# w2 in 16 KB rows per partition, with the up and gate products evacuated in permuted order

## The diff under test

The hidden units of an expert are dealt to partitions in another order. Before, hidden unit 128 f + p was in partition p of column group f; after, it is unit 4 p + f. So w2's two halves each become one row of 16 KB per partition (two neighbouring rows of w2), at a pitch of 32 KB. To match, the two evacuations of the up and gate products read PSUM with a stride of four elements (2 KB banks of 512, taken as 128 by 4) and write `a1` and `a3` contiguously, so that `turn` still takes 128 neighbouring columns.

```diff
-        w2_v = e_w2.rearrange("l e (h c p) n -> p (l e) h c n", h=2, p=P)
+        w2_v = e_w2.rearrange("l e (p h c) n -> p (l e) h c n", h=2, p=P)
...
             def a_up(n_):
                 a.wait_ge(slot_free, used(n_, 2))
                 a.wait_ge(e_hT, n_ + 1)
-                A.activation(a1, psb[0][:, :], cp).then_inc(e_a1, 1)
+                A.activation(v3(a1, P), psb[0][:, :].rearrange("p (q f) -> p f q", f=EC), cp).then_inc(e_a1, 1)
...
             def v_up(n_, q):
                 v.wait_ge(slot_free, used(n_, 4))
                 v.wait_ge(e_hT, n_ + 1)
-                V.tensor_scalar(a3, psb[1][:, :], g_slot[:, q:q + 1], None, ALU.mult).then_inc(e_a3, 1)
+                V.tensor_scalar(v3(a3, P), psb[1][:, :].rearrange("p (q f) -> p f q", f=EC), g_slot[:, q:q + 1], None,
+                                ALU.mult).then_inc(e_a3, 1)
```

## The computation

```python
def hierarchical_moe(xn, rg_w, rg_b, re_w, re_b, w1, w3, w2):
    ...
    expert_id = g_idx * EXPERTS_PER_GROUP + e_idx
    gate = jnp.sum(jax.nn.one_hot(expert_id, N_EXPERTS, dtype=f32) * e_w[..., None], axis=1)
    h = jax.nn.silu(jnp.einsum('td,edf->tef', t, w1)) * jnp.einsum('td,edf->tef', t, w3)
    h = h * gate[:, :, None].astype(h.dtype)
    y = jnp.einsum('tef,efd->td', h, w2)
```

## The kernel as it stood

| | |
|---|---|
| median of 3 runs | 1506.79 us (1506.26 to 1512.43) |
| profiled execution | 1511.94 us, span 1510.2 us |
| TensorE busy | 1402.8 us (93%) |
| VectorE, ScalarE busy | 556.5 us (37%), 378.3 us (25%) |
| chain that ended last | TensorE 55%, DMA 21% (all of it experts' weights) |
| expert transfers | 198 of 2048 KB (132 into `ring`, 66 into `reg_e`), 22.5 and 23.6 us from issue to landing |
| mean granted TensorE clock | 0.980 |

### Its profile

How to read it: one execution, slowest core, us unless ns; L and a number is a source line. 1 busy time by engine, 2 the same in 40 slices (tenths; PEclk the granted TensorE clock), 3 DMA queues, 4 the chain that set the end, 5 groups by cost and what they waited for, 6 DMA issues and landing times.

```text
span 1510.2 us, 20813 instructions
## 1 busy us (share of the span) xinstructions
PE 1402.8 (93%) x8310; PEld 803.5 (53%) x8310; DVE 556.5 (37%) x1056; ACT 378.3 (25%) x655; POOL 220.7 (15%) x205
## 2 busy tenths in 40 slices
PE   6999989989889599999999999999999999999996
PEld 5874778877568435445435434434444354344343
DVE  4898611441640533223223232332232231322325
ACT  3210148646345511111111021021011111210212
POOL 2000075557477300000000000000000000000000
PEclk9999999999899799999999999999999999999998
DMA  8433343334236489999999999999999999999993
GB/s 202 166 112 111 140 167 112 112 112 167 103 121 278 196 364 425 426 424 428 427 424 427 428 426 424 427 427 426 426 427 428 424 428 427 426 425 428 427 425 133
DMA packets 80682, 484.19 MB, mean 321 GB/s; under 512 B 17393, under 2 KB 17474, under 8 KB 46210
## 3 DMA queue, kind: packets, MB, share of 16 engines
q1 hardware_dynamic: 79842, 481.28, 78.0%
q10 hardware_dynamic: 672, 2.10, 0.4%
q0 software_dynamic: 128, 0.26, 0.1%
HBM read 481.53 MB, written 2.10 MB: 320 GB/s over the span
## 4 chain that ended last, share of the span: by engine, by line
PE 55%; DMA 21%; DVE 4%; ACT 3%; issue 1%; POOL 0%; POOLq 0%; DVEq 0%; ACTq 0%
PE ps L1764 22%; DMA ring<-in_expert_w_dram 21%; PE ps L1782 9%; PE ps L1436 9%; PE ps L1742 6%; PE ps L1772 3%; PE ps L1793 2%; PE ps L1794 1%; DVE reg_e L1112 1%; PE ps L1754 1%; DVE reg_e L1108 1%; ACT reg_t L811 1%; DVE reg_e L1097 0%; ACT reg_e L718 0%; PE ps L1692 0%
## 5 line engine op out<-in xcount | busy, mean ns | idle before, releaser
L1764 PE MATMUL ps<-ring,reg_y 128*64 128x512 f32 x1056 | 240.1, 598 | 31.7 <-DMA ring<-in_expert_w_dram 31.7
L1764 PE MATMUL ps<-reg_e,reg_y 128*64 128x512 f32 x1056 | 234.7, 593 | 0.8 <-DVE reg_y L1297 0.8
L1782 PE MATMUL ps<-ring,reg_y 128*64 128x512 f32 x1056 | 233.5, 595 | 0.8 <-DVE reg_y L1312 0.8
L531 POOL TENSOR_TENSOR w_lo<-ring,w_hi 128x512 fp32r<-128x512 f32 x144 | 185.9, 1315 | 107.0 <-ACT w_hi L597 104.9
L1318 DVE TENSOR_TENSOR y_lo_t<-ps,y_hi_t 64x512 fp32r<-64x512 f32 x132 | 90.9, 689 | 213.0 <-ACT y_hi_t L840 211.6
L1764 PEld LDWEIGHTS ps<-ring,reg_y 128*64 128x64 f32 x1056 | 70.5, 136 | 183.4 <-issue 128.8
L840 ACT ACTIVATE y_hi_t<-ps 64x512 fp32r<-64x512 f32 x132 | 78.1, 591 | 335.0 <-PE ps L1782 332.6
L1764 PEld LDWEIGHTS ps<-reg_e,reg_y 128*64 128x64 f32 x1056 | 74.6, 137 | 154.8 <-issue 143.2
L1782 PEld LDWEIGHTS ps<-ring,reg_y 128*64 128x64 f32 x1056 | 72.8, 137 | 134.7 <-issue 132.1
L1327 DVE TENSOR_TENSOR reg_x<-ps,reg_x 128x512 f32<-128x512 f32 x136 | 87.4, 684 | 122.5 <-PE ps L1794 122.5
L1308 DVE TENSOR_SCALAR reg_y<-ps,lamv 128x512 f32<-128x512 f32 x33 | 24.8, 751 | 256.5 <-PE ps L1764 256.5
(11 more groups left out here) (363 smaller groups left out, 1591.4 us busy)
## 6 DMA issues: line engine op xcount, KB each, us to landing
ring<-in_expert_w_dram SPq DMA_DIRECT2D x132, 2048.0 KB, 22.5
reg_e<-in_expert_w_dram SPq DMA_DIRECT2D x66, 2048.0 KB, 23.6
ring<-in_w_in_dram SPq DMA_DIRECT2D x20, 2048.0 KB, 8.1
ring<-in_w_out_dram SPq DMA_DIRECT2D x8, 2048.0 KB, 7.9
reg_x<-in_x_dram SPq DMA_DIRECT2D x4, 1024.0 KB, 9.3
out_dram<-reg_x SPq DMA_DIRECT2D x4, 512.0 KB, 2.7
reg_e<-in_ssm_w_glu_dram ACTq DMA_DIRECT2D x1, 1024.0 KB, 10.8
reg_d<-in_final_norm_g_dram ACTq DMA_DIRECT2D x1, 1024.0 KB, 4.7
```

Source lines behind the costliest of these rows:

```text
L531: G.tensor_tensor(w_lo[:, i % BUFS, :], unit(u % SLOTS_A)[:, c, :], w_hi[:, i % BUFS, :], ALU.subtract).then_inc(row_lo, 1)
L1764: last = M(psb[m][64 * i:64 * i + 64, :], xeT[:, cc, 64 * q:64 * q + 64], unit(s)[:, c, :], start=cc < 2, stop=cc >= DC - 2)
L1782: last = M(psb[3 + i // 2][64 * (i % 2):64 * (i % 2) + 64, :], hT[:, 2 * half + f, :], unit2(s)[:, f, 512 * i:512 * i + 512], start=half = ...
```

## Forecast, written ahead of the run

Weight transfers were taken to bound the experts' stage; w2's rows would lose 0 to 6 us or gain at most 2 or 3, strided evacuations nothing until the last experts: 1508 us, 8 times in 10 between 1501 and 1516.

## Timing with the edit

About level: a run takes 0.25% less time than it did.

The kernel became a little faster: 1505.39 us, median of 20 runs (1503.87 to 1507.15), against 1508.01 us of the kernel before in the same session (20 runs, 1506.26 to 1512.89). The ratio is 0.9975, with a 95% interval of 0.9967 to 0.9984. The profiled execution took 1505.6 us, span 1503.8 us.

The account below looks back on a forecast made before the run.

Parts of the forecast that it names:

- What bounds the stage: About 560 to 1470 us: transfers set the pace, DMA share 1.01 at 426 to 427 GB/s, TensorE idle 2.5 to 5 us in 100.
- That 8 KB rows are no slower: Experts' transfers: w2's 8 KB rows pass at 432 GB/s, w1's and w3's 16 KB rows at 424 and 421.
- a loss of 0 to 6 us: w2's 66 transfers, 138 MB: 320 us at 432 GB/s, 326 us at 424; nothing to gain beyond 2 or 3 us.
- the share of 1.03: DMA share in w2's window, 999.2 to 1009.1 us: a hint that window edges make part of the rate difference.
- That the strided evacuations cost nothing: Up and gate evacuations: even doubled from 0.75 us, 0.75 us lost per expert pair hides under transfer waits until the last experts.
- forecast of no measurable change: Whole program: 1508 us; chances 0.17 faster by over 0.5%, 0.63 within 0.5%, 0.20 slower by over 0.5%.

## Looking back

### Why the prediction of no change was wrong

**The main cause.** w2 moves faster in rows of 16 KB than in rows of 8 KB, and the experts' stage waits for its transfers, so that time shows. Each row is one packet, one piece that a DMA engine moves. A packet of 8 KB takes 314 ns and one of 16 KB 614.9 ns, so 13 ns of packet time fall away for each 16 KB of w2. The experts' stage, from its first product with w1 to its last wait for a transfer of w3, fell from 913.03 to 908.42 us. With w2 in 8 KB rows again, within the same 32 KB of each partition as in the changed kernel and with strided evacuations, the stage took 913.10 us and the ratio to the kernel before was 0.9999. With 16 KB rows in another order of addresses the stage took 908.41 us, and with all weights in 8 KB rows 922.96 us.

**What bounds the stage: right.** The prediction said that from 560 us on the transfers set the pace, since the DMA engines' share was 1.01 throughout and TensorE idled a few per cent ahead of the gate products. The runs confirm it: the stage moved with the length of the transfers' rows (908, 913 and 923 us with none, a third and all in 8 KB rows) and not with the order of the addresses or the evacuations. The Trainium skill, "DMA: Bandwidth & Descriptors", section "Where 436 GB/s comes from", puts the ceiling of the 16 ports at 435.2 GB/s; the 426 and 428 GB/s here lie below it. The trace agrees in another way too: a packet of 16 KB takes 300.9 ns more than one of 8 KB, and 8 KB in 300.9 ns on each of 16 engines would be about 436 GB/s.

**That 8 KB rows are no slower: wrong, and the step that failed.** The prediction compared the rates of three windows, each meant to hold one pair of transfers: 432 GB/s while w2 passed (9.9 us), 424 and 421 while w1 and w3 passed. From these it took w2's change to 16 KB rows as a loss of 0 to 6 us, with at most 2 or 3 us to gain; the stage gained 4.6 us. It saw the share of 1.03 beside the 432, but set it aside as a hint of edges. With all weights in 8 KB rows the rate over 800 us was 422 GB/s, so 432 was no rate of such rows but came from the window's edges. 432 GB/s in 9.9 us are 4.28 MB, more than the 4.19 MB of the two transfers, and by the packet records that window holds 400 of w2's 512 packets of 8 KB and 61 packets of 16 KB, while w3's window holds 104 of 8 KB. A share over 1 says the same: more packet time than the window had. Rate over share tells what a byte costs: 432 / 1.03 = 419, 424 / 1.00 = 424, 421 / 0.99 = 425. Read so, the same three rows have w2 slower by about 1.3%, and its 138 MB take 330 us at 419 and 326 us at 424.5, a gain of 4 us. That this comes so near to 4.6 us is in part luck, as the windows are mixed and a share printed to 0.01 can be off by half a per cent; the sign is what the rows could have told.

**That the strided evacuations cost nothing: right.** The vector evacuation takes 751 ns and the scalar one 597 ns with the stride and without it. With the 16 KB rows and the old, contiguous evacuations (a kernel that computes something else, with the same instructions and bytes) the program took 1504.36 us, ratio 0.9971 (0.9961 to 0.9982), not to be told from the whole change at 0.9975.

**The size.** The time lies in the range of 1501 to 1516 us, and the gain is within half a per cent, as was thought likeliest, but that is no merit of the reading: the range is over three times as wide as the effect. What fell is the forecast of no measurable change. Of the packet time saved per expert, 208 ns (16 pairs of 8 KB packets on each engine at 13 ns), the stage shows about 150 ns: over seven rounds of two experts the waits for w3 stood 59.04 us apart before (1028.39 to 1441.66 us) and 58.73 us after (1025.15 to 1436.29 us). The share of the queue says where the rest went: it is over 100%, so packets overlap, and by more with 8 KB packets (100.8%, and 101.3% with all weights so) than without (100.6%). Why they overlap more is not shown.

**What stays open.** The medians of the whole program differ by 2.6 us and the ratio says 3.8 us (2.4 to 5.0 by its interval), while the stage gave 4.6. TensorE's clock ahead of the experts blurs the whole. In 29 further executions the kernel before took 1506.2 to 1508.4 us where its mean granted clock was 0.981 to 0.984, and 1508.0 to 1512.7 us where it was 0.980 or less. Two profiles show where: with the clock at 1.00 and 0.89 in the windows 300 to 345 and 380 to 425 us (the kernel with w2 back in 8 KB rows and strided evacuations) the first product started at 524.07 us, with 0.95 and 0.81 there (the kernel before) at 528.63 us. All 20 executions of the changed kernel had 0.979 to 0.981, as had the 24 of the two other kernels with w2 in 16 KB rows; of the 47 with w2 in 8 KB rows whose clock is known, 25 had more. At 0.980 or less the medians are 1511.0 us (14 executions of the kernel before) and 1505.6 us (15 of the changed kernel), so at a like clock the change is worth more than the medians of all say. These stretches lie ahead of where the change acts, and no run shows why no execution with 16 KB rows had the higher clock.

### What to carry to other kernels

Where a stage waits for its transfers and the DMA engines are busy all the time, as here, the time of a packet is the price. Rows of 8 KB took 2.1% more packet time than rows of 16 KB, and with all weights in 8 KB rows the rate was 422 GB/s against 428, 1.5% less. Permuting an inner index of the product to lengthen a weight's rows can then pay, if the permutation can ride on an evacuation that is made anyway; for a third of the bytes it gave a quarter of a per cent of the program. Before two rates of short windows are compared, divide each by its DMA share, or check the bytes against the transfers that the window is meant to hold. A difference of a few microseconds between two single spans should be split by stage first, as the clock at the start and the end moves them by as much.

### What was not expected of the hardware

- Packets of 8 KB take 314 ns and of 16 KB 614.9 ns. If the rest of the time goes with the bytes, that is a fixed 13 ns per packet, still visible at these sizes. The Trainium skill, "DMA: Bandwidth & Descriptors", section "Why small descriptors are slow (HBM only)", tells of a fixed overhead per packet on trn2, with 256-byte descriptors as its example. The trace's two sizes fit one (314 and 614.9 ns); its cause inside the engine is not shown here.
- The order of the addresses made no difference: 16 KB rows back to back (stage 908.41 us) and at a pitch of 32 KB (908.42 us) are alike.
- Reading PSUM with a stride of four float32 elements took no longer than contiguously, on either engine (597 and 751 ns for 128 x 512).
